# Paired right-hand sides in four projections of an encoder layer: one 416-column matmul for the high weights

**Profile.** The page is one execution under the profiler, slowest core; times in us unless marked ns, Lnnn a source line. Parts: engine busy times, 40 slices in busy tenths (PEclk is TensorE's granted clock), DMA queues, the critical chain, the costliest instruction groups (busy, mean ns, idle before and its releaser), DMA issues.

```text
span 639.9 us, 14848 instructions; the slowest of 8 cores (635.0 to 639.9 us)
## 1 busy us (share of the span) xinstructions
PE 584.2 (91%) x4718; PEld 556.1 (87%) x4718; DVE 440.7 (69%) x826; ACT 353.2 (55%) x806; POOL 241.1 (38%) x486
## 2 busy tenths in 40 slices
PE   2887999999999888889999999999999999999994
PEld 1776889878888788779999898999999999999994
DVE  4887665573673672888877575657699999995441
ACT  4573536454447572757766474537466666665440
POOL 3567576675583782362111102610122323320000
PEclk9998799999999986989999999999999999999997
DMA  8544012001020132332243354335366656658531
GB/s 240 151 141 139 26 35 66 26 26 52 26 75 2 31 130 89 100 99 70 97 153 100 99 174 135 124 111 179 121 198 202 202 198 200 203 170 237 183 89 54
DMA packets 25339, 76.04 MB, mean 119 GB/s; under 512 B 3632, under 2 KB 6704, under 8 KB 25136
## 3 DMA queue, kind: packets, MB, share of 16 engines
q1 hardware_dynamic: 25264, 75.09, 37.5%
HBM read 74.24 MB, written 0.84 MB: 117 GB/s over the span
## 4 chain that ended last, share of the span: by engine, by line
PE 70%; DVE 8%; issue 7%; POOL 7%; ACT 5%; DMA 2%; DVEq 0%; POOLq 0%; ACTq 0%; SPq 0%
PE bank L743 10%; PE bank L745 9%; PE bank L744 9%; PE bank L770 5%; PE bank L771 5%; PE bank L772 5%; PE ps_s L743 5%; PE ps_s L744 5%; PE ps_s L745 4%; PE turned L884 2%; PE ps_o L911 2%; PE ps_s L788 2%; DVE wkv_lo L1374 1%; PE ps_s L787 1%; PE ps_m L911 1%
## 5 line engine op out<-in xcount | busy, mean ns | idle before, releaser
L1488 DVE TENSOR_TENSOR blk_lo<-blk_raw,blk_hi 128x1024 fp32r<-128x1024 f32 (+1 forms) x104 | 125.9, 1213 | 28.5 <-ACT blk_hi L1160 28.4
L1160 ACT CAST blk_hi<-blk_raw 128x1024 fp32r<-128x1024 f32 (+1 forms) x108 | 110.4, 1024 | 33.6 <-PE bank L745 31.1
L770 PE MATMUL bank<-wkv_hi,xk_hi 128*128 128x256 f32 x320 | 98.7, 308 | 18.8 <-DVE xk_lo L1383 11.5
L771 PE MATMUL bank<-wkv_lo,xk_hi 128*128 128x256 f32 x320 | 93.9, 294 | 0.0
L772 PE MATMUL bank<-wkv_hi,xk_lo 128*128 128x256 f32 x320 | 93.9, 293 | 0.0
L770 PEld LDWEIGHTS bank<-wkv_hi,xk_hi 128*128 128x128 f32 x320 | 64.7, 202 | 24.1 <-issue 24.1
L771 PEld LDWEIGHTS bank<-wkv_lo,xk_hi 128*128 128x128 f32 x320 | 65.0, 203 | 0.0
L772 PEld LDWEIGHTS bank<-wkv_hi,xk_lo 128*128 128x128 f32 x320 | 64.8, 202 | 0.0
L732 POOL TENSOR_TENSOR gated<-conv 128x206 f32<-128x206 f32 x22 | 32.1, 1461 | 86.5 <-DVE conv L1672 74.5
L745 PE MATMUL bank<-h_hi,blk_lo 128*128 128x208 f32 x224 | 61.6, 275 | 0.0
L744 PE MATMUL bank<-h_lo,blk_hi 128*128 128x208 f32 x224 | 61.6, 275 | 0.0
(11 more groups left out here) (267 smaller groups left out, 1958.6 us busy)
## 6 DMA issues: line engine op xcount, KB each, us to landing
blk_raw<-in_blocks SPq DMA_DIRECT2D x100, 512.0 KB, 4.1
w_raw<-in_w_in_units SPq DMA_DIRECT2D x22, 384.0 KB, 3.2
x_raw<-in_x_turned SPq DMA_DIRECT2D x8, 512.0 KB, 6.8
blk_raw<-in_blocks SPq DMA_DIRECT2D x8, 384.0 KB, 3.3
x_raw<-in_mem_turned SPq DMA_DIRECT2D x2, 512.0 KB, 5.1
mem_raw<-in_mem_turned SPq DMA_DIRECT2D x1, 1024.0 KB, 4.8
xq_raw<-in_window_turned SPq DMA_DIRECT2D x1, 832.0 KB, 10.8
x<-in_window_turned SPq DMA_DIRECT2D x1, 832.0 KB, 6.6
```

The costliest lines, as they stand in the source:

```text
L770: nc.tensor.matmul(out, x[0][:, k, :], w_hi[:, k, :], start=k == 0, stop=False)
L771: nc.tensor.matmul(out, x[0][:, k, :], w_lo[:, k, :], start=False, stop=False)
L1160: nc.scalar.copy(blk_hi[:, b % RING, 0:k, :], blk_raw[:, b % RAWS, 0:k, :]).then_inc(blk_hi_done, 1)
L1488: nc.vector.tensor_tensor(blk_lo[:, b % RING, 0:k, :], blk_raw[:, b % RAWS, 0:k, :], f32(blk_hi[:, b % RING, 0:k, :]), ALU.subtract).then_ ...
```

**Starting point.**

| what | value |
|---|---|
| time, median of 3 runs | 640.91 us (640.52 to 645.13) |
| span of the profiled execution, slowest core | 639.9 us (cores 635.0 to 639.9) |
| TensorE busy | 584.2 us, 91% |
| TensorE weight loads busy | 556.1 us, 87% |
| VectorE busy | 440.7 us, 69% |
| ScalarE busy | 353.2 us, 55% |
| GpSimd busy | 241.1 us, 38% |

**Reference program.**

```python
x = x + concat([d_out, g_out]) @ w_out               # output projection
h = rmsnorm(x, norm_xattn_g)
q = h @ w_xq                                         # cross query, 4 heads of 256
p = softmax(q @ mk.T * X_HD ** -0.5)                 # mk, mv: 256 memory rows
o = p @ mv
x = x + o @ w_xo                                     # cross output
h = rmsnorm(x, norm_ffn_g)
u = conv3(h @ w_up);  a, b = split(u)
x = x + (silu(a) * b) @ w_down                       # down projection
y = rmsnorm(x, final_norm_g)
```

**Change tried.** The high and low parts of x lie side by side in one tile (mix_pair, h_pair, o_pair, g_pair). For each slice, one matmul takes both with the high weights, into two neighbouring ranges of a bank, and the low weights are multiplied with the high part into the second range. VectorE adds the two ranges to the residual in two steps. For the cross query ScalarE copies the second range out and VectorE adds the first; the row scale no longer multiplies q but the maxima and, as the scale of the exponential, the scores. The up projection keeps its three matmuls.

```diff
+            def paired(b, bank, x, width, k0, count, blk_k0=0, first=True, last=True):
+                for k in range(count):
+                    w_hi, w_lo = (z[:, b % RING, blk_k0 + k, :] for z in (blk_hi, blk_lo))
+                    both = x[:, k0 + k, :, 0:width].rearrange("p s c -> p (s c)")
+                    nc.tensor.matmul(bank[:, 0:2 * width], w_hi, both, start=first and k == 0, stop=False)
+                    ins = nc.tensor.matmul(bank[:, width:2 * width], w_lo, x[:, k0 + k, 0, 0:width], start=False, stop=last and k == count - 1)
+                return ins
...
             xq(0)
             row_sums(KT - 1, 0, WIN, sq2)
             xq(1)
-            spread_rows(0)
             for m in (2, 3):
                 xq(m)
...
-            def spread_out():
-                act.wait_ge(row_spread, 1)
-                nc.scalar.copy(row_scale[:, :], ps_t[0][:, 0:WIN]).then_inc(row_ready, 1)
+            def q_cross(m):
+                act.wait_ge(xq_done, m + 1)
+                if m >= 2:
+                    act.wait_ge(q_summed, m - 1)
+                nc.scalar.copy(q_part[:, m % 2, :], xq_bank(m)[:, WIN:2 * WIN]).then_inc(q_parted, 1)
             def q_high(m):
-                act.wait_ge(q_scaled, m + 1)
-                nc.scalar.mul(q_hi[:, m, :], raw[:, m % 2, :], X_SCALE).then_inc(q_hi_done, 1)
+                act.wait_ge(q_summed, m + 1)
+                nc.scalar.copy(q_hi[:, m, :], raw[:, m % 2, :]).then_inc(q_hi_done, 1)
+                if m + 1 < KT:
+                    q_cross(m + 1)
                 if m:
                     block_hi(XQ0 + m + 4)
...
+                                         bias=neg_max[0:r, c:c + 1], scale=q_scale[0:r, q:q + 1], accum_out=row_sum[0:r, c:c + 1]).then_inc(x_exp, 1)
...
+            def add_up(out, bank, width, rest, done):
+                nonlocal steps
+                nc.vector.tensor_tensor(out, bank[:, width:2 * width], rest, ALU.add).then_inc(dve_step, 1)
+                steps += 1
+                dve.wait_ge(dve_step, steps)
+                nc.vector.tensor_tensor(out, bank[:, 0:width], out, ALU.add).then_inc(done, 1)
...
-                nc.vector.tensor_tensor(raw[:, m % 2, :], xq_bank(m)[:, 0:WIN], row_scale[:, :], ALU.mult).then_inc(q_scaled, 1)
+                nc.vector.tensor_tensor(raw[:, m % 2, :], xq_bank(m)[:, 0:WIN], q_part[:, m % 2, :], ALU.add).then_inc(q_summed, 1)
...
             def cross_max(h):
+                if h == 0:
+                    dve.wait_ge(q_scale_done, 2)
+                dve.wait_ge(x_raw_max, 2 * h + 2)
+                for q, (_, r) in enumerate(QT):
+                    c = 2 * h + q
+                    nc.vector.tensor_tensor(neg_max[0:r, c:c + 1], neg_max[0:r, c:c + 1], q_scale[0:r, q:q + 1], ALU.mult).then_inc(x_max, 1)
```

More of the change, by code:

```diff
@@ L318, in build @@
         nat_sq = at("nat_sq", [P, UNIT_COLS], F32, 167.5)
-        mix_hi, mix_lo = at("mix_hi", [P, KT, WIN], F32R, 64), at("mix_lo", [P, KT, WIN], F32R, 70.5)
+        mix_pair = at("mix_pair", [P, KT, 2, WIN], F32R, 64)
         mv_hi, mv_lo = at("mv_hi", [P, MEM_TILES, D], F32R, 101), at("mv_lo", [P, MEM_TILES, D], F32R, 109)
@@ L323, in build @@
         x1 = at("x1", [P, KT, WIN], F32, 123.5)
-        h_hi, h_lo = at("h_hi", [P, KT, WIN], F32R, 130), at("h_lo", [P, KT, WIN], F32R, 136.5)
+        h_pair = at("h_pair", [P, KT, 2, WIN], F32R, 130)
         q_hi, q_lo = at("q_hi", [P, KT, WIN], F32R, 143), at("q_lo", [P, KT, WIN], F32R, 149.5)
-        o_hi, o_lo = at("o_hi", [P, KT, WIN], F32R, 156), at("o_lo", [P, KT, WIN], F32R, 162.5)
+        o_pair = at("o_pair", [P, KT, 2, WIN], F32R, 156)
         x2 = at("x2", [P, KT, WIN], F32, 169)
@@ L335, in build @@
         up = at("up", [P, UPS, WIN], F32, 189.75)
-        g_hi, g_lo = at("g_hi", [P, FT, OWN], F32R, 32), at("g_lo", [P, FT, OWN], F32R, 50)
+        g_pair = at("g_pair", [P, FT, 2, OWN], F32R, 32)
+        q_part = at("q_part", [P, 2, WIN], F32, 189.75)
         x3 = at("x3", [P, KT, OWN], F32, 123.5)
@@ L362, in build @@
         coef = column("coef", 2)
+        q_scale = column("q_scale", 2)
         assert used[0] <= KB
@@ L412, in build @@
             sem(n) for n in ("row_squared", "row_summed", "row_mean", "row_rstd", "row_diag", "row_spread", "row_ready"))
-        xq_done, q_scaled, q_hi_done, q_split = sem("xq_done"), sem("q_scaled"), sem("q_hi_done"), sem("q_split")
+        q_parted, q_scale_done, x_raw_max = sem("q_cross_products_out"), sem("q_scale_done"), sem("x_raw_max")
+        xq_done, q_summed, q_hi_done, q_split = sem("xq_done"), sem("q_summed"), sem("q_hi_done"), sem("q_split")
         x_score, x_max, x_exp, x_inv, x_scaled, x_turned, xt_hi, xt_split, x_mixed, o_hi_done, o_split = (
@@ L716, in _ @@
                 if n == 0:
+                    pool.wait_ge(row_rstd, 2)
+                    for q, (q0, r) in enumerate(QT):
+                        nc.gpsimd.tensor_scalar(q_scale[0:r, q:q + 1], sub_rstd[0:r, q:q + 1], X_SCALE, 1.0, ALU.mult, ALU.mult).then_inc(q_scale_done, 1)
+                if n == 0:
                     block_lo(XQ0 + 4)
@@ L819, in mem_block @@
                     ins.then_inc(mem_done, 1)
-            def dense(b, out, x_hi, x_lo, k0=0, count=KT, first=True, last=True):
-                w = [z[:, b % RING, :, :] for z in (blk_hi, blk_lo)]
-                return three(out, [((w[0][:, k, :], w[1][:, k, :]), (x_hi[:, k0 + k, :], x_lo[:, k0 + k, :])) for k in range(count)], first=first, last=last)
+            def paired(b, bank, x, width, k0, count, blk_k0=0, first=True, last=True):
[5 more added lines that the diff above has]
+                return ins
             def w_out(m, quarter):
@@ L840, in w_out @@
                         pe.wait_ge(mixed_split, k + 1)
-                    ins = three(late_banks[m % 4][:, 0:WIN], [((w[0][:, k, :], w[1][:, k, :]), (mix_hi[:, k, :], mix_lo[:, k, :]))],
-                                first=k == 0, last=k == KT - 1)
+                    ins = paired(b, late_banks[m % 4], mix_pair, WIN, k, 1, k, first=k == 0, last=k == KT - 1)
                 if quarter == QUARTERS - 1:
@@ L942, in spread_rows @@
             def spread_rows(n):
-                pe.wait_ge(row_diag, 2 * n + 2)
+                pe.wait_ge(row_diag, 2 * n)
                 for q0, r in QT:
@@ L962, in xq @@
                 if m >= 6:
-                    pe.wait_ge(q_scaled, m - 1)
+                    pe.wait_ge(q_summed, m - 1)
                 elif m >= 4:
-                    pe.wait_ge(q_scaled, m - 3)
+                    pe.wait_ge(q_summed, m - 3)
                 elif m < 2:
@@ L970, in xq @@
                         pe.wait_ge(h1_split, k + 1)
-                    w = [z[:, b % RING, k, :] for z in (blk_hi, blk_lo)]
-                    ins = three(xq_bank(m)[:, 0:WIN], [(w, (h_hi[:, k, :], h_lo[:, k, :]))], first=k == 0, last=k == KT - 1)
+                    ins = paired(b, xq_bank(m), h_pair, WIN, k, 1, k, first=k == 0, last=k == KT - 1)
                 ins.then_inc(xq_done, 1)
@@ L977, in cross_score @@
                 if h < 2:
-                    pe.wait_ge(q_scaled, h + 3)
+                    pe.wait_ge(q_summed, h + 3)
                 if h >= 2:
@@ L987, in cross_turn @@
                 pe.wait_ge(x_scaled, 2 * h + 2)
-                if h == 0:
-                    pe.wait_ge(row_ready, 1)
                 if h >= 2:
@@ L1011, in xo @@
                     if m == 0:
-                        pe.wait_ge(q_scaled, KT)
+                        pe.wait_ge(q_summed, KT)
                     elif m in (2, 3):
@@ L1017, in xo @@
                 pe.wait_ge(o_split, k0 + count)
-                w = [z[:, b % RING, :, :] for z in (blk_hi, blk_lo)]
-                ins = three(late_banks[m % 4][:, 0:WIN], [((w[0][:, k, :], w[1][:, k, :]), (o_hi[:, k, :], o_lo[:, k, :])) for k in range(k0, k0 + count)],
-                            first=k0 == 0, last=k0 + count == KT)
+                ins = paired(b, late_banks[m % 4], o_pair, WIN, k0, count, k0, first=k0 == 0, last=k0 + count == KT)
                 if k0 + count == KT:
@@ L1072, in _ @@
                         pe.wait_ge(h2_split, k + 1)
-                    ins = three(late_banks[n % 4][:, 0:WIN], [((w[0][:, k, :], w[1][:, k, :]), (h_hi[:, k, :], h_lo[:, k, :]))], first=k == 0, last=k == KT - 1)
+                    ins = three(late_banks[n % 4][:, 0:WIN], [((w[0][:, k, :], w[1][:, k, :]), (h_pair[:, k, 0, :], h_pair[:, k, 1, :]))], first=k == 0, last=k == KT - 1)
                 ins.then_inc(up_done, 1)
@@ L1089, in _ @@
                         pe.wait_ge(x3_done, m - 1)
-                    ins = dense(b, ps[m % 2][:, 0:OWN], g_hi, g_lo, k0, count, first=i == 0, last=i == len(DOWN_PARTS) - 1)
+                    ins = paired(b, ps[m % 2], g_pair, OWN, k0, count, first=i == 0, last=i == len(DOWN_PARTS) - 1)
                     ins.then_inc(down_done, 1)
@@ L1257, in _ @@
                         act.wait_ge(merged, 2 * (t - DIFF_HEADS) + 2)
```

(61 more changed lines are left out.)

**Outcome.** Slower: a run takes 0.67% more time than it did.

| what | before | after |
|---|---|---|
| time, median of 13 runs each, taken side by side | 642.61 us | 646.89 us |
| ratio, 95% interval | | 1.0067 (1.0044 to 1.0091) |
| span of the profiled execution | 639.9 us | 645.1 us |

The account below looks back on a forecast made before the run. The prediction took TensorE to bound all four stages. Savings of -13.7 us and new costs of +8.8 summed to -4.9, so 636.0 us, 0.8% faster, in a range of 629.5 to 641.0.

Parts of the forecast that it names:

- -13.7 us of savings: TensorE: down projection -6.3, output projection -2.3, first four query columns -1.2, cross output -2.0, dropped spreading matmuls -1.9 us.
- +8.8 of new costs: Two longer tails from the second add, +0.8 us, and last transposes coming later through ScalarE's new order, +8.0 us.
- A slice of 128 rows costs 0.30 us instead of 0.336: TensorE, each input slice: three matmuls, 0.336 us, become one long of 0.188 and one short of 0.112, 36 ns less.
- The down projection gains 6.3 us: Down projection: 176 slices, each 36 ns cheaper, with nothing else waiting there: -6.3 us.
- the last transposes come 8 us later: Cross-attention: ScalarE's new order idles TensorE behind columns 7 and 6 and at the last head, +8.0 us from column 3's end.
- the third: Cross-attention, last head: 1 us more of idle TensorE from the new order on ScalarE.
- The step that failed: All matmul stages: durations such as 0.188 and 0.112 us were used throughout the sum, with no term for a lowered clock.
- The first four query columns gain 3.1 us: Cross query, first four columns: -1.2 us from cheaper slices; dropping the spreading matmuls, -1.9 (1.50 idle, some 0.4 work).
- The output projection gains 2.3 us: Output projection: 64 slices, each 36 ns cheaper on TensorE: -2.3 us.
- its tail costs a part of 0.8: The second add on VectorE makes two tails longer: +0.8 us for both.
- The rest of the cross output gains 2.0: Cross output behind the last head's transposes: 56 slices, each 36 ns cheaper: -2.0 us.
- The way to slower that was named: Long matmul takes as long as the two it replaces, no slice saving, stalls remain: 648 us; chance of slower 0.05.

**Why the prediction was wrong.**

The main cause of the measured +0.67% is that the copy of a query column's cross products was put one column ahead in ScalarE's order. ScalarE waits there for TensorE, while TensorE soon waits for results that ScalarE holds back: two waits, 8.2 us together. Then TensorE ran on at a lowered clock, 0.86 from the first head's scores to the last head's transposes. With the copy alone moved back to its own column, the ratio to the kernel before went from 1.0067 to 0.9986; with the whole cross query put back to three matmuls a slice it went to 0.9918. So the place of the copy is about half of what the new cross query costs, and the rest of its change the other half.

The forecast was 636.0 us, 0.8% faster, from -13.7 us of savings and +8.8 of new costs. Point by point:

- **A slice of 128 rows costs 0.30 us instead of 0.336.** It does, 0.299 in the down projection, but by two errors that cancel: 0.20 for the long matmul instead of 0.188, and 0.10 for the short one instead of 0.112.
- **The down projection gains 6.3 us.** It gained 5.8 (61.4 to 55.6), and kept that when the query was put back. One new wait of 0.7 us, for the last low part of the gated values, stands in it.
- **TensorE waits nearly 5 us behind query column 7, about 4 behind column 6, another 1 at the last head, and the last transposes come 8 us later.** The first two waits were 4.8 and 3.4; the third did not appear. With both waits filled by matmuls whose sums nobody reads, so that the clock stayed up, the stretch from the first scores to the last transposes took 33.8 us against 25.6 before: 8.2 later. The reading of the order behind the two waits was right; that the total comes to 8 without the third is in part luck.
- **The step that failed is the price of the matmuls in the sum: every one runs at full clock.** Their durations came from stretches with a granted clock of 1.00, and the sum let TensorE wait for some 10 us and kept that clock. In the changed kernel the stretch had a granted clock of 0.86: after the wait of 4.8 us the next twelve matmuls of 208 columns took 0.22 us each instead of 0.112, and the stretch took 36.9 us. Filling the waits gave 3.1 us back, and the ratio fell from 1.0067 to 1.0010. The forecast was 0.992, so this stretch is not the whole miss; the points below hold the rest.
- **The first four query columns gain 3.1 us.** On three cores they did (13.3 to 10.1 us). On the other five they took 11.6 or 13.2, the latter on the slowest core, where 6.8 us ran at a granted clock of 0.50. Before, one core of eight had such a piece. The wait for the squares just ahead was 1.15 us there, in a stretch in which TensorE idled 4.3 us (2.4 before). These waits alone do not decide it: three cores had the same ones and no such piece, as had five in the run with the scaling of the maxima moved to ScalarE. What decides it stays open.
- **The output projection gains 2.3 us and its tail costs a part of 0.8.** Together it took 33.1 us before and after: TensorE was busy 1.9 us less in it and idle 1.9 us more, the longest single waits being 1.1 us for the last low part of the attention's result (1.0 before) and 1.15 us for the last squares, behind the second add, where TensorE did not wait before.
- **The rest of the cross output gains 2.0.** It gained 1.2 on the slowest core; on three others a piece at half clock fell in it.

On the slowest core the span grew by 5.2 us where the sum said -4.9, a gap of 10.1. The stretch of the cross-attention holds 3.3 of it (11.3 for 8.0), the query columns 3.0 (-0.1 for -3.1), the output projection 1.9 (0 for -2.3 and half of the 0.8 for the tails), the rest of the cross output 0.8, the down projection 0.5, and 0.8 came before the change acts; the end was 0.2 better than forecast. The two that show a lowered clock are 6.3 of the 10.1. The way to slower that was named, a long matmul as long as the two that it replaces, did not occur (0.20 us against 0.224); that its 648 us lie near the measured 646.89 is chance.

The Trainium skill (TensorE: Matmul & The Clock Gate, section "What's actually happening") says that the clock has two levels, 1.2 and 2.4 GHz, and depends on how busy the engine has been recently. The traces agree: 0.50 in a piece of the query columns and 1.00 around it, and 1.00 throughout the cross-attention's stretch once its waits were filled.

The late copy alone did not bring the forecast back, since a second cost was hidden behind the first. With the copy moved, a wait of 5.5 us was left, and two multiplications of one column took 2.38 us together on VectorE instead of 0.23, as long as the subtraction that GpSimd ran. Putting them on ScalarE as well took the wait to 3.6 us, and the ratio to 0.9979, which the intervals do not tell from 0.9986. The Trainium skill (SBUF — State Buffer, section "Who interferes with whom") says that a VectorE instruction with two inputs in SBUF contends with a GpSimd instruction that reads SBUF. The trace agrees: both ran 2.38 us side by side. In the changed kernel the maxima of one head, read from PSUM, ran inside such a subtraction (from 425.15 us, it from 424.44 to 426.78) and took 0.74 us for two, as elsewhere.

**What to carry to other kernels.**

A piece of work put ahead in an engine's fixed order carries its wait with it: look at what stands behind it, and who wants that. A wait of some microseconds on TensorE can be dearer than its length, here 3.1 us on top of 8.2; price what follows at the lower clock too, or give TensorE something to do. When matmuls get cheaper by a tenth, the chains of small instructions that they covered can come to light, and what is added to such a chain should be priced as a wait.

**What the runs showed of the hardware.**

- Forty matmuls whose sums nobody reads, put where TensorE waited, made a stretch shorter: 36.9 us at a granted clock of 0.86 became 33.8 us at 1.00.
- A pair of matmuls of 412 and 206 columns took 0.20 + 0.10 us where 0.188 + 0.112 were expected: behind a long matmul the short one does not pay the 0.112 us that it takes in a row of its like, and the long one takes more than expected.
- Two VectorE instructions on one column each took 2.38 us together, instead of 0.23, while GpSimd ran a subtraction of 2.38 us.
